# A two-layer decoder kernel: the second block's first mixer rearranged between the weight passes, one query chunk's weights in the gather ring

**Profile.** How to read it: one execution, slowest core, us unless ns; L and a number is a source line. 1 busy time by engine, 2 the same in 40 slices (tenths; PEclk the granted TensorE clock), 3 DMA queues, 4 the chain that set the end, 5 groups by cost and what they waited for, 6 DMA issues and landing times.

```text
span 3300.3 us, 18324 instructions
## 1 busy us (share of the span) xinstructions
PE 1683.4 (51%) x5280; PEld 844.2 (26%) x5280; DVE 2401.2 (73%) x2771; ACT 333.7 (10%) x783; POOL 1514.8 (46%) x1042
## 2 busy tenths in 40 slices
PE   7995466575577662547377763556277700000000
PEld 4955322232222231323122232332122200000000
DVE  1129674676777568866977577966976689999999
ACT  1110000110111101100111112110011100000000
POOL 0105342353565545644766544644756643333332
PEclk9997799788899996779699977788699955555555
DMA  9669799899999999999999999999999999999997
GB/s 336 229 242 411 295 421 420 349 394 421 422 421 421 419 420 411 411 416 421 422 421 420 421 419 414 388 422 422 421 422 421 422 422 422 421 422 421 422 422 332
DMA packets 215948, 1319.82 MB, mean 400 GB/s; under 512 B 23536, under 2 KB 23600, under 8 KB 70832
## 3 DMA queue, kind: packets, MB, share of 16 engines
q0 software_dynamic: 147728, 1074.86, 78.7%
q1 hardware_dynamic: 68128, 243.86, 18.7%
HBM read 1316.54 MB, written 2.10 MB: 400 GB/s over the span
## 4 chain that ended last, share of the span: by engine, by line
issue 29%; POOL 21%; DMA 20%; PE 16%; DVE 12%; ACT 2%; DVEq 0%; POOLq 0%; PEldq 0%; SPq 0%; ACTq 0%
POOL ring L511 21%; DMA ring<-in_peer_v,eidx 10%; DVE ps L1400 9%; PE ps L995 7%; DMA A<-in_w_in 4%; PE ps L795 3%; PE ps L811 3%; DMA ring<-in_peer_u,eidx 3%; DMA A<-in_peer_wq 2%; PE ps L945 1%; PE ps L791 1%; ACT A L629 1%; DVE X L1400 1%; ACT KT L629 1%; PE ps L1016 0%
## 5 line engine op out<-in xcount | busy, mean ns | idle before, releaser
L511 POOL DMA_INDIRECT ring<-in_peer_u,eidx x512 | 762.8, 1490 | 965.2 <-DVE dots L1391 797.0
L1391 DVE CUSTOM_DVE_ANT_0 kdup<-ring,H 128x2048 bf16<-128x2048 f32 x384 | 880.0, 2292 | 286.8 <-DMA ring<-in_peer_u,eidx 279.4
L511 POOL DMA_INDIRECT ring<-in_peer_v,eidx x512 | 734.2, 1434 | 641.0 <-DVE ps L1400 189.9
L1400 DVE SCALAR_TENSOR_TENSOR X<-ring,wgt,X 128x1024 f32<-128x1024 f32 (+1 forms) x384 | 578.6, 1507 | 263.6 <-DMA ring<-in_peer_v,eidx 253.7
L995 PE MATMUL ps<-ring,KT 128*128 128x512 f32 x608 | 302.0, 622 | 209.9 <-DMA ring<-in_peer_v,eidx 147.3
L995 PE MATMUL ps<-ring,A 128*128 128x512 f32 x608 | 297.1, 611 | 92.2 <-ACT A L629 48.7
L1400 DVE SCALAR_TENSOR_TENSOR ps<-ring,wgt,ps 128x2048 f32<-128x2048 f32 x127 | 299.1, 2355 | 18.4 <-DVE ps L1400 5.2
L1391 DVE CUSTOM_DVE_ANT_0 kdup<-ring,ps 128x2048 bf16<-128x2048 f32 x128 | 292.8, 2288 | 21.2 <-DMA ring<-in_peer_u,eidx 15.6
L995 PEld LDWEIGHTS ps<-ring,KT 128*128 128x128 f32 x608 | 106.4, 194 | 403.6 <-issue 244.7
L774 PE MATMUL ps<-ident,gainT 128*128 128x128 f32 x192 | 25.5, 298 | 322.5 <-DVE wgt L1447 319.2
L995 PEld LDWEIGHTS ps<-ring,A 128*128 128x128 f32 x608 | 103.1, 189 | 286.2 <-ACT A L629 125.1
(11 more groups left out here) (291 smaller groups left out, 1990.7 us busy)
## 6 DMA issues: line engine op xcount, KB each, us to landing
ring<-in_w_in SPq DMA_DIRECT2D x18, 2048.0 KB, 12.3
PR<-in_peer_wq SPq DMA_DIRECT2D x32, 1024.0 KB, 16.1
PR<-in_w_out SPq DMA_DIRECT2D x24, 1024.0 KB, 13.7
PR<-in_w_in SPq DMA_DIRECT2D x24, 768.0 KB, 14.6
ring<-in_w_out SPq DMA_DIRECT2D x8, 2048.0 KB, 9.4
A<-in_peer_wq SPq DMA_DIRECT2D x16, 1024.0 KB, 16.1
A<-in_w_out SPq DMA_DIRECT2D x12, 1024.0 KB, 12.4
A<-in_w_in SPq DMA_DIRECT2D x12, 768.0 KB, 14.6
```

The lines of the kernel that those rows point to most:

```text
L511: pool.indirect_dma_start(ring[:, n % RING, :], None, table, bass.IndirectOffsetOnAxis(eidx[:, b, n:n + 1], 0)).then_inc(landed[n % RING], 16)
L1391: V.tensor_tensor_reduce(out=junk, in0=ring[:, s % RING, :], in1=last_h if phase == 6 else H[:, b, :], scale=1.0, scalar=0.0, op0=ALU.mult ...
L1400: V.scalar_tensor_tensor(out=acc, in0=ring[:, s % RING, 0:cols], scalar=weight, in1=acc, op0=ALU.mult, op1=ALU.add).then_inc(ring_free, 1)
```

**Timings so far.**

| | before |
|---|---|
| median of 3 runs | 3301.86 us (3299.7 to 3306.68) |
| profiled execution: its time / its span | 3302.28 us / 3300.3 us |
| busy: PE, DVE, ACT, POOL | 51%, 73%, 10%, 46% |
| HBM read | 1316.54 MB, 400 GB/s over the span |
| DMA queues: software (gathers), hardware (weights) | 1074.86 MB, 243.86 MB |

**Reference program.**

```python
def even_mixer(x, positions, norm_g, w_in, sinks, conv_w, w_out):
    h = rms_norm(x, norm_g)
    q, k, v, bg, cg, hx = jnp.split(h @ w_in, IN0_SPLITS, axis=-1)   # 2048 x 4608
    q, k = partial_rope(q, positions), partial_rope(k, positions)
    a_out = sliding_window_gqa(q, k, v, sinks)      # 16 heads, window 128
    b_out = short_gated_conv(bg, cg, hx, conv_w)    # bg * conv3(cg * hx)
    return x + jnp.concatenate([a_out, b_out], axis=-1) @ w_out

def peer_ffn(h, w_q, sub_keys, u, v):               # per block of 128 tokens
    q = (xb @ w_q).reshape(BLOCK, PEER_HEADS, 2, PEER_HALF)
    s = jnp.einsum('thcd,hcnd->thcn', q, sub_keys)
    ...                                             # top 16 of 128, twice, then top 16 of 256
    g = jax.nn.softmax(best_s, axis=-1)
    act = jax.nn.gelu(jnp.einsum('thkd,td->thk', u[eidx], xb), approximate=False)
    return jnp.einsum('thk,thkd->td', g * act, v[eidx])

def reference(...):
    for layer in range(2):
        x = even_mixer(x, ...) if layer % 2 == 0 else odd_mixer(x, ...)
        x = x + peer_ffn(rms_norm(x, g_ffn), wq, keys, u, v)
    return rms_norm(x, norm_final)
```

**Change tried.**

- ScalarE, not VectorE, puts in the norm of block 1 (norm 2). The rows of `X` are turned raw; ScalarE's copies out of PSUM multiply by the gain, which in the turned layout is a value per partition, and the copies of the three input passes multiply by the inverse root. VectorE computes the root alone.
- The three `in0b` passes use banks 1 to 3, 4 to 6 and 4 to 6 (before: 0 to 2, 4 to 6, 0 to 2). The turning and the four parts of block 1's attention stand between the rows k of passes 2 and 3, and `conv_done` is awaited at row 8 of `out0`.
- Query chunk 1 of `wq0` (4 MB) is loaded as two tiles of 2 MB into the ring's memory, ahead of chunks 2 and 3. Gather slot 4 and on of phase 0 waits until they are used.
- VectorE's pieces get places counted by slot (`FIRST_AT`), attention ahead of the convolution; those of the other phases stay.
- In phase 1 TensorE takes half the columns from slot 24 on (before: 32).

```diff
@@ -40,15 +40,16 @@
 
 
 
-TRANSPOSES = [("h0", 0, 4), ("qk0", 0, 3), ("x1", 0, 3), ("keys0", 0, 4), ("x1", 1, 1), ("h0", 1, 4), ("g0", 0, 3),
-              ("g0", 1, 3), ("qk0", 1, 3), ("h1", 1, 4), ("q0", 1, 4)] + [
+TRANSPOSES = [("h0", 0, 4), ("qk0", 0, 3), ("x1", 0, 3), ("keys0", 0, 4), ("x1", 1, 1), ("h0", 1, 4), ("qk0", 1, 3),
+              ("g0", 0, 3), ("g0", 1, 3), ("h1", 1, 4), ("q0", 1, 4)] + [
     (name, b, n) for b in (0, 1) for name, n in (("h2", 4), ("cq", 1), ("qk1", 7), ("keys1", 4 * (1 - b)), ("h3", 4), ("q1", 4))]
 
 
 
 
-LARGE = [("in0_qkv", 0, 6, 3, 3, 0), ("in0_conv", 0, 12, 0, 0, 0), ("out0", 0, 8, 4, 0, 4)]
-SMALL = [("wq0", 0, 16, 5, 5, 0), ("in0b", 0, 16, 1, 3, 0), ("in0b", 1, 16, 1, 3, 0), ("in0b", 2, 16, 1, 3, 0),
+LARGE = [("in0_qkv", 0, 6, 3, 3, 0), ("in0_conv", 0, 12, 0, 0, 0), ("out0", 0, 8, 4, 0, 4),
+         ("wq0_ring", 0, 2, 0, 0, 0)]
+SMALL = [("wq0", 0, 12, 5, 5, 0), ("in0b", 0, 16, 1, 3, 0), ("in0b", 1, 16, 1, 3, 0), ("in0b", 2, 16, 1, 3, 0),
          ("out0", 1, 16, 1, 0, 1), ("wq0", 1, 16, 1, 4, 0)] + [
     (name, b, *row) for b in (0, 1)
     for name, *row in (("in1", 8, 1, 2, 0), ("uq", 6, 2, 6, 0), ("out1", 16, 1, 0, 1), ("wq1", 16, 1, 4, 0))]
@@ -64,7 +65,7 @@
 
 
 
-SHARED = {1: 32, 3: 24, 5: 24}
+SHARED = {1: 24, 3: 24, 5: 24}
 DVE_COLS = 1024
 XBANKS = (1, 2, 3)
 DIAGS = 8
@@ -212,7 +213,7 @@
         XG = PR[:, 0:2048]
         MTB = MTf.rearrange("p (b k t) -> p b k t", b=NB, t=P)
         MT1 = MTB[:, 0, :, :]
-        QT0 = [t.rearrange("p (k t) -> p k t", t=P) for t in (Hf[:, 2048:3072], PR[:, 0:1024])]
+        QT0 = [t.rearrange("p (k t) -> p k t", t=P) for t in (Hf[:, 2048:3072], PR[:, 8192:9216])]
         rope_tmp0 = Hf[:, 0:2048].rearrange("p (k n) -> p k n", k=4)
         rope_tmp1 = MTf[:, 1024:2048].rearrange("p (k n) -> p k n", k=4)
 
@@ -309,6 +310,8 @@
             def cols(t, n, at=0):
                 return [t[:, at + k * P:at + (k + 1) * P] for k in range(n)]
 
+            if stage == "h0" and b:
+                return pack(cols(X[:, b, :], KT_), lambda i: HT1[:, i:i + 4, :])
             if stage in ("h0", "h1", "h2", "h3"):
                 return pack(cols(H[:, b, :], KT_), lambda i: HT1[:, i:i + 4, :])
             if stage == "g0":
@@ -388,20 +391,25 @@
             load_chunks(n0 + 8, w_in0, 3 + CONV_ORDER[4], 2)
             load_chunks(tiles_before("out0"), w_out0, 0, 4)
 
-            def load_quarters(name, b, w, tiles):
+            def load_quarters(n, w, c, tiles):
 
                 w = w.rearrange("(q k p) n -> q p k n", q=4, p=P)
-                n0 = tiles_before(name, b)
-                with sp.Fori(0, 4) as i:
-                    for q in range(4):
-                        slot = (n0 + q) % WSLOTS
-                        sp.wait_ge(s_used, i * 4 + (n0 + q + 1))
-                        sp.dma_start(tiles[slot], w[q][:, :, bass.ds(i * CH, CH)]).then_inc(s_loaded[slot], 16)
+                for q in range(4):
+                    slot = (n + q) % WSLOTS
+                    sp.wait_ge(s_used, n + q + 1)
+                    sp.dma_start(tiles[slot], w[q][:, :, c * CH:(c + 1) * CH]).then_inc(s_loaded[slot], 16)
 
             sp.wait_ge(w_used, tiles_before("out0"))
             sp.wait_ge(pv_done, 4)
             sp.wait_ge(conv_done, 1)
-            load_quarters("wq0", 0, peer_wq0, tiles_l0)
+            load_quarters(tiles_before("wq0"), peer_wq0, 0, tiles_l0)
+            for h in range(2):
+                n = tiles_before("wq0_ring") + h
+                sp.wait_ge(w_used, n - WSLOTS + 1)
+                sp.dma_start(wtile(n % WSLOTS), peer_wq0.rearrange("(h k p) n -> h p k n", h=2, p=P)[h][:, :, CH:2 * CH]
+                             ).then_inc(w_loaded[n % WSLOTS], 16)
+            for c in (2, 3):
+                load_quarters(tiles_before("wq0") + 4 * (c - 1), peer_wq0, c, tiles_l0)
 
             def load_rows(name, b, w, rows):
 
@@ -504,6 +512,8 @@
                 for n in range(SLOTS):
                     if phase == 0 and n % PEER_K == 0:
                         pool.wait_ge(heads_routed, n // PEER_K + 1)
+                    if phase == 0 and n == 2 * (tiles_before("wq0_ring") % WSLOTS):
+                        pool.wait_ge(w_used, sum(row[2] for row in LARGE))
                     pool.wait_ge(ring_free, phase * SLOTS + n + 1)
                     at = phase * SLOTS + n - RING
                     if at >= 0 and shared_before(at // SLOTS, at % SLOTS + 1):
@@ -512,7 +522,7 @@
                                             bass.IndirectOffsetOnAxis(eidx[:, b, n:n + 1], 0)
                                             ).then_inc(landed[n % RING], 16)
 
-            pool.wait_ge(w_used, sum(row[2] for row in LARGE))
+            pool.wait_ge(w_used, tiles_before("wq0_ring"))
             for layer in range(2):
                 for b in range(NB):
                     if layer or b:
@@ -670,26 +680,41 @@
             squares(1)
             copy_queries("wq0")
 
+            act.wait_ge(x1_loaded, 16)
+            nc.scalar.activation(H[:, 1, :], X[:, 1, :], ACT.Square, accum_out=stat[:, 0, 1:2]).then_inc(sq_done, 1)
+            for n in range(4):
+                act.wait_ge(tr_done, tr_before("h0", 1) + n + 1)
+                for i in range(4):
+                    last = nc.scalar.activation(HT1[:, 4 * n + i, :], bank(4 + n)[:, i * P:(i + 1) * P], ACT.Identity,
+                                                scale=gainT[:, 0, 4 * n + i:4 * n + i + 1])
+                last.then_inc(tr_copied, 1)
+            act.wait_ge(var_ready, 3)
+            nc.scalar.activation(stat[:, 3, 1:2], stat[:, 2, 1:2], ACT.Sqrt).then_inc(root_ready, 1)
+            gate_exp(0, 0)
+            act.wait_ge(h_ready, norm_before(3))
+
             def copy_in0(c, dst, bank0):
+
                 act.wait_ge(chunk_done, chunk_before("in0b", c) + 1)
                 for i in range(3):
-                    nc.scalar.copy(dst[:, i * CH:(i + 1) * CH], bank(bank0 + i)).then_inc(chunk_copied, 1)
-
-            act.wait_ge(x1_loaded, 16)
-            squares(2)
-            copy_transposes("h0", 1, range(4, 8))
-            gate_exp(0, 0)
-            copy_in0(0, QKV1, 0)
+                    nc.scalar.activation(dst[:, i * CH:(i + 1) * CH], bank(bank0 + i), ACT.Identity,
+                                         scale=stat[:, 5, 1:2]).then_inc(chunk_copied, 1)
+
+            copy_in0(0, QKV1, 1)
+            copy_transposes("qk0", 1, range(0, 3))
+            exps(0, 4)
+            copy_out(0, 4)
+            exps(0, 5)
+            copy_out(0, 5)
+            exps(0, 6)
             act.wait_ge(routed, 1)
-            act.wait_ge(roped, 2)
             copy_in0(1, in0_out, 4)
             copy_transposes("g0", 0, range(4, 7))
-            copy_in0(2, in0_out, 0)
-            copy_transposes("g0", 1)
-            copy_transposes("qk0", 1, range(4, 7))
-            for q in range(4, 8):
-                exps(0, q)
-                copy_out(0, q)
+            copy_out(0, 6)
+            exps(0, 7)
+            copy_out(0, 7)
+            copy_in0(2, in0_out, 4)
+            copy_transposes("g0", 1, range(4, 7))
             act.wait_ge(chunk_added, added_after("out0", 1))
             squares(3)
             copy_transposes("h1", 1)
@@ -740,7 +765,7 @@
             for c in range(4):
                 nc.scalar.copy(bank(4 + c), X[:, 1, c * CH:(c + 1) * CH]).then_inc(lifted, 1)
             gelus(1, 1)
-            act.wait_ge(gain_spread, 6)
+            act.wait_ge(gain_spread, 5)
             for c in range(4):
                 nc.scalar.copy(last_gain[:, c * CH:(c + 1) * CH], bank(c)).then_inc(lifted, 1)
             squares(8)
@@ -842,10 +867,12 @@
                 transpose_bank(XBANKS[0], transposes("x1", 1)[0][0])
                 pe.wait_ge(tr_copied, tr_before("x1", 1) + 1)
 
-            def whole_rows(name, b, rows, lhs, bank0=4):
+            def whole_rows(name, b, rows, lhs, bank0=4, convolved=0):
 
                 n = tiles_before(name, b)
                 for k in range(KT_):
+                    if convolved and k == 8:
+                        pe.wait_ge(conv_done, convolved)
                     pe.wait_ge(s_loaded[n % WSLOTS], 16 * (n // WSLOTS + 1))
                     for c in range(4):
                         last = nc.tensor.matmul(bank(bank0 + c), lhs[:, k, :], rows[n % WSLOTS][:, c * CH:(c + 1) * CH],
@@ -932,12 +959,9 @@
 
             def late_mixer():
 
-                pe.wait_ge(part_read, 3)
-                spread_gain(0, 4)
-                pe.wait_ge(h_ready, norm_before(3))
+                pe.wait_ge(x1_loaded, 16)
                 transpose_stage("h0", 1, 4)
-                pe.wait_ge(part_read, 4)
-                for p, bank0 in enumerate((0, 4, 0)):
+                for p, bank0 in enumerate((1, 4, 4)):
                     n, c0 = tiles_before("in0b", p), copied_before("in0b", p)
                     for k in range(KT_):
```

(93 more changed lines are left out.)

**Estimate beforehand.** The prediction took transfers, at about 420 GB/s, as the bound. Filling three pauses, 10.0 + 24.2 + 18.7 = 52.9 us, less about 8 us for new short pauses, gave 45 us gained: 3257 us, range 3243 to 3283 us.

**Outcome.** The edit saved 1.5% of the run time.

| | before | after |
|---|---|---|
| median | 3302.8 us (3299.7 to 3306.68, 4 runs) | 3252.36 us (3251.77 to 3252.94, 4 runs) |
| ratio | | 0.9846, 95% interval 0.9834 to 0.9858 |
| span of the profiled execution | 3300.3 us | 3250.8 us |
| HBM read, rate over the span | 1316.54 MB, 400 GB/s | 1316.54 MB, 406 GB/s |

What follows compares the result with a forecast made beforehand.

Steps and rivals of the forecast that it cites:

- The first pause: From 220 to 240 us almost nothing moves; query chunk 1's 4.19 MB now land in free ring slots, worth 10.0 us.
- The bound: Where the change acts, transfers bound the kernel at about 420 GB/s; VectorE's lost norm and TensorE's larger share give nothing.
- the second pause: 340 to 420 us, 293 GB/s: raw transposes, banks 1 to 3 and the third chunk's earlier end recover 24.2 us.
- The third pause: 600 to 680 us, 322 GB/s: attention between waiting passes loses 18.7 us; spreading it over passes 2 and 3 recovers that.
- The 8 us for new pauses: VectorE's fixed places among the dots and first gathers still at about 250 us: about 8 us taken off the gain.
- The way to a slower end: Attention's chain stops gathers and weights in turn, giving back 52.9 us and up to 24.8 us more, about 3327 us; slower 0.04.

**Why the prediction was right, and where single steps of it were not.**

**The main cause.** The kernel is bound by its transfers, about 420 GB/s in the long stretches without a pause, and the change fills three pauses of them with the same bytes. Before, 5.96 MB were moved from 200 to 240 us, 293 GB/s from 340 to 420 us and 322 GB/s from 600 to 680 us; after, 10.22 MB, 419 GB/s and 422 GB/s. At 420 GB/s that is 10.1 + 24.0 + 19.0 us. The kernel went from 3302.8 to 3252.4 us, 50.4 us. The first pause is filled by query chunk 1 in the ring's memory, the second by the new order of the routing and the new banks, of which each alone takes away a good part, and the earlier end of the queries, and the third by the earlier passes and by the attention between their rows.

**The bound.** The prediction took the transfers as the bound and VectorE's time as worth nothing. That held. With TensorE's share of the first weighted sum put back from slot 24 to slot 32, which has VectorE do 8 slots in full width and not half, the kernel took 3251.35 us, no more than with the change. What was worth nothing is the amount of VectorE's work; the order of its work was worth 29 us alone (see the second pause). The Trainium skill, page "DMA: Bandwidth & Descriptors", section "Specifications", gives 435 GB/s as the ceiling of the ports into SBUF and about 358 GB/s as one core's part of the memory. The 420 GB/s here lie under the first and above the second, so the second did not bind in this run of one core.

**The first pause, 10.0 us forecast** for query chunk 1, whose load no longer waits for chunk 0's use. Right in its cause, and near in its size. With that chunk alone loaded through the small slots again the changed kernel took 3260.96 us, 8.6 us more, and from 220 to 240 us 3 GB/s were moved. The chunk in the ring also costs something: the gathers' fifth slot waits 8.0 us for its use.

**The third pause, 18.7 us forecast**, all of it for the attention that stood behind the passes. The pause was there, but the attention was not all of it. With the attention alone put back behind the passes the changed kernel took 3265.89 us, 13.5 us more; 350 GB/s over 80 us are 13.3 us. The rest had another cause, which the prediction did not name: before, VectorE reached its place for the convolution at 570 us, while the third pass ended only at 602 us, and stood for the columns that ScalarE copies out.

```profile
DVE MT L1615 <- ACT PR L546: 35.5, 1, 35.5
```

```profile
600.00:620.00 20.00, 15.23 (x61) 7.87 (x59) 14.64 (x13) 4.60 (x9) 6.76 (x3) 1.00 0.63 252
```

In these 35.5 us no dot frees a slot of the ring. As long as the pass asks for weights that costs nothing: from 580 to 600 us VectorE has no instruction and 421 GB/s are moved. But when the pass is over the weights stop too, and before the first dot of 610 us is done and a gather is asked for, nothing at all is moved for about 5 us. From 600 to 620 us that loses 20 x (1 - 252/420) = 8.0 us. In the three kernels whose passes end earlier VectorE has no such stand, and the pause is smaller: 13.3 us with the attention put back in the changed kernel, 10.0 us in the kernel before with only the first pass's banks changed, 13.1 us with only the routing's order and places changed. So the three terms of the sum are the pauses' prices, and not those of the parts of the change that were named for them.

What the attention's own part costs is read from the dots. From 620 to 640 us before, and from 640 to 660 us after, TensorE has no instruction and no weights are moved. VectorE's dots (L1391, L1437; two instructions each) in the two stretches: busy us (x instructions), TensorE's clock, DMA share and GB/s, before and then after:

```profile
620.00:640.00 20.00, 14.48 (x13) 0.54 0.86 344
```

```profile
640.00:660.00 20.00, 16.57 (x15) 0.50 1.01 420
```

6.5 dots of 1.05 MB in 20 us are 341 GB/s, and 344 were measured: when no weights are asked for, a ring slot comes free only with a dot, and the gathers run at VectorE's pace. Before, VectorE was busy for 19.6 us, 5.1 of them with other pieces than dots; after, for 18.7 us, with 2.1 for others. The 7.5 dots of after would be 393 GB/s, and 420 were moved: more gathers were open from earlier, 17.3 us from issue to landing in the median against 7.2 before. A dot after a dot starts every 2.33 us, which by these figures would ask for some 450 GB/s. So weights that stand still cost time only while VectorE does something other than dots, or stands itself.

**The second pause, 24.2 us forecast.** Its sum was right to 0.2 us, and its explanation was incomplete. The prediction named the raw turning, the banks and the earlier end of the queries. The norm moved to ScalarE is worth little beside the rest: with it back on VectorE the changed kernel took 3255.67 us, 3.3 us more. And the prediction took the fixed places of VectorE's pieces only as a cost; their new order and places are a part that closes most of this pause alone. The pause was a chain: VectorE stands 24.8 us, from 328 to 353 us, for ScalarE's squares, which come behind the queries' end near 350 us; then come the rest of chunk 2's routing, with four dots between the pieces, the reading of chunk 3's scores in PSUM bank 0, and only then the first pass at 399 us, with four tiles of its weights loaded and no further weights asked for. Two parts of the change cut this chain, each by itself:

| kernel | time | first pass starts | GB/s, 340 to 420 us |
|---|---|---|---|
| before | 3302.8 us | 399.4 us | 293 |
| before, first pass to banks 1 to 3 | 3283.13 us | 363.6 us | 343 |
| before, routing's order and places | 3273.63 us | 357.9 us | 387 |
| changed, ring chunk, norm and banks undone | 3267.66 us | 357.2 us | 387 |
| changed, routing's order and places undone | 3250.96 us | 330.7 us | 420 |
| changed | 3252.36 us | 327.3 us | 419 |

The new order does two things. It fills VectorE's stand for the squares with routing and dots (24.8 us before, 0.2 us with order and places alone, 26.2 us with the banks alone), and it reads bank 0 two dots behind the norm. The new banks make that reading no matter to the first pass and leave the stand. Order and places alone take 17.9 us off this pause, the banks alone 9.5. What takes away the last 6.3 us is not shown part by part: with the ring chunk or the norm alone undone the changed kernel still moves 417 and 403 GB/s in the stretch, with both undone and the pass behind the reading again 387. A part whose removal costs nothing (the places, in the changed kernel) was worth 29 us alone on the kernel before. The Trainium skill, page "Perfetto Trace Analysis", section "Matmuls", advises to let independent matmul groups rotate through the PSUM banks, so that the emptying of one bank lies beside the next group's matmuls. The run with the banks alone agrees: 20 us for a first bank of 1 and not 0.

**The 8 us for new pauses.** Too much. What came is 1.5 us from 260 to 280 us, where GpSimd has waited 8.0 us for the ring chunk's use, and 3.6 us from 960 to 1060 us (406 for 421 GB/s), together 5.1 us. The latter lies from 1000 to 1040 us (401 and 370 GB/s): VectorE does two pieces of routing of about 7 us there with four weighings between, GpSimd waits 5.4 and 5.8 us for it, and hardly any weights are moved (0.47 MB in 40 us). It is the same pattern as in the other pauses, and it does not occur in the kernel with the attention put back behind the passes (420 GB/s). This is read from the traces alone. The 2.9 us by which the 8 us were too many are a little over half of what the time lies under the forecast of 3257 us.

**The way to a slower end**, attention and passes stopping each other, did not come: from 420 to 500 us, with the attention between the rows of the passes, the changed kernel moves 419 GB/s.

Left open: how the 29 us of the places divide between order and slots, and how much of the change's gain the banks hold when only they are undone. That the banks matter in the changed kernel is therefore argued from the kernel before, and not measured.

**What to carry to other kernels.**

In a kernel bound by transfers, first sum its pauses, (1 - rate / full rate) x length, and ask in each which buffer no request could be made for, and what had to be read or used to free it. Follow that back through all engines: here the reading of one PSUM bank by an engine busy with other pieces kept four loaded tiles of weights (768 KB each) unused and the weights' queue empty. Look for the moment at which two queues stop together: VectorE stood 35.5 us, but only the end of the weight pass made a pause of it. Price the parts of a change by taking each away and by giving each alone, since two that cut the same chain show 0 us and 29 us for the same edit.

**What the runs showed that was not expected.**

- The three weight passes moved earlier shorten a pause some 200 us later: with the banks alone, 9.5 us of the gain lie from 340 to 420 us and about as much behind the third pass, where VectorE no longer stands for the convolution's columns.
- TensorE idle for over 40 us costs nothing: from 620 to 660 us the changed kernel's TensorE has no instruction, and 422 GB/s are moved. In the first 20 us 2.77 MB of that are weights, in the second it is gathers alone.

```profile
620.00:660.00 40.00, 0.00 (x0) 0.00 (x0) 29.69 (x26) 2.00 (x2) 20.99 (x12) 0.52 1.01 422
```
